# A two-layer decoder trunk on eight cores: normalisation of the gating values and splits of mixed values moved from GpSimd to VectorE

## The chip, the cores and the metric
One Trainium2 chip, eight cores, one program on all of them. The metric is the device time of the slowest core in microseconds (us). A kernel was run three times; a further execution was recorded by the hardware profiler. Engines: PE is TensorE, PEld its weight load, ACT ScalarE, DVE VectorE, POOL GpSimd, SP SyncE, whose queue issues most loads.

## What is computed
The reference has two layers over 1024 positions of width 1024. What follows is the first half of layer 0, in which the change lies:

```
uv = gelu(h[..., :2 * A_WIDTH])                  # h = x @ w_in
v = layer_norm(uv[..., A_WIDTH:], ln_g, ln_b)
s = einsum('gts,bcsgd->bctgd', tril(w_s), v) + b_s      # in chunks of 128 positions
a_out = uv[..., :A_WIDTH] * s                    # spatial gating
b_out = nsa(q, ...)                              # sparse attention, 8 heads
y = concatenate([a_out, b_out]) @ w_out
x = layer_norm(ALPHA * x + y); x = layer_norm(ALPHA * x + swiglu(x))
```

Layer 1 is a convolution module and a second SwiGLU.

## The kernel before
Each core computes 128 positions of its own (TM) and 32 ahead of them (TX is 160) and projects the keys and values of all 1024 positions itself; nothing is exchanged between cores. Every weight comes as a chunk of 128x1024 float32 from HBM into one of the raw buffers (`w_raw`, 4; after the attention also `late_raw`, 5) and is used as two parts: ScalarE casts the high part (`w_hi`, L389), and VectorE or GpSimd subtracts it from the raw values and writes the low part in bf16 (`w_lo`, L398). That subtraction is called a split here. TensorE multiplies by both parts. `plan_stream` says for each chunk which engine splits it (L152), which buffer it takes and what frees it; SP loads a chunk when the split of the one before it in that raw buffer is done.

The order of work on each engine is written out by hand in `tensor_program`, `scalar_program`, `vector_program` and `pool_program`; engines meet in semaphores, and each engine runs its instructions in order. `upto(n)` in one of them issues that engine's share of the splits up to chunk n.

The attention has ten units: for each of two key-value heads four query heads and one unit for the 32 positions ahead of the core's own. In pass `u` of its loop VectorE scales the first part of the probabilities of unit u+1 (`scales`, L1318 and L1323), sums the output of unit u-1 (`outs`, `o_sum`, L1332), adds biases to the scores of unit u+2 (`adds`, L1311), scales the other parts of unit u+1 and adds the rest. ScalarE exponentiates (`exps`, L1067), copies turned probabilities out of PSUM (`turned`, L1077) and casts the high part of outputs (`out_hi`, `cat_r`, L1094; it waits for `o_sum`) and, in the passes of `AT_UNIT`, 2 to 6, of one output weight each. VectorE splits that weight in the middle of the same pass, unless the chunk is GpSimd's.

Beside this runs the gating. `gv_rstd` (L1370, end of pass 1) releases the normalisation of `v_gm`, two tiles of 128x512, on GpSimd (L1624 to L1626). TensorE's `spatial` (L683), in passes 3 and 4, waits for it (`gv_norm`) with all that follows on TensorE. VectorE adds the bias (`mix_f`, L1374), GpSimd multiplies by u (L1632), ScalarE casts the high part in passes 6 and 7 (L1115), and GpSimd writes the bf16 copy `cat_b` and the low part of `cat_r` (L1636, L1638). Then GpSimd splits the output weights 1, 4 and 7, and later writes the diagonals of the convolution. The first output product (`w_out`) needs all of that, and `outputs("w_out")` follows, in which VectorE adds, splits, and sums squares for the layer norm (L1446 to L1460).

Of the kernel before, what the change touches and what calls it, by code (L numbers as in the profile page):

```python
# [28 lines left out]
KT = D // P  # L29
# [11 lines left out]
GROUPS = 4  # L41
# [89 lines left out]
def plan_stream(sems):  # L131
# [7 lines left out]
    for n, item in enumerate(STREAM):  # L139
# [10 lines left out]
        else:  # L150
            c.slot = weights % SLOTS if weights < early else late_slots[(weights - early) % len(late_slots)]
            on_pool = weights < 2 or 12 <= weights < early and weights % 3 == 2  # L152
# [28 lines left out]
def build(nc, a):  # L181
# [707 lines left out]
    MIX_UNIT, MIX_HI_UNIT = (3, 4), (6, 7)  # L889
# [326 lines left out]
    def vector_program(dve):  # L1216
# [136 lines left out]
        for u in range(len(UNITS)):  # L1353
# [6 lines left out]
            if u in AT_UNIT:  # L1360
                upto(after(("w_out", AT_UNIT.index(u))), dve)
# [6 lines left out]
            if u == 1:  # L1368
                dve.wait_ge(gv_sd, 1)
                nc.vector.reciprocal(v_rstd[:], v_rstd[:]).then_inc(gv_rstd, 1)  # L1370
            if u in MIX_UNIT:
                pair = MIX_UNIT.index(u)
                dve.wait_ge(mix_full, pair + 1)
                nc.vector.tensor_tensor(mix_f[:, 2 * pair:2 * pair + 2, :], mix_ps, bs[:, 2 * pair:2 * pair + 2, :],  # L1374
                                        ALU.add).then_inc(mix_f_ok, 1)

# [178 lines left out]
    def pool_program(pool):  # L1555
# [65 lines left out]
        pool.wait_ge(gv_rstd, 1)  # L1621
        for n in range(2):
            x = v_gm[:, n, :]
            pool_wait(nc.gpsimd.tensor_scalar(x, x, v_mean[:, n, 0:1], v_rstd[:, n:n + 1], ALU.subtract, ALU.mult))  # L1624
            pool_wait(nc.gpsimd.tensor_tensor(x, x, gm_gb[:, 0, :], ALU.mult))
            nc.gpsimd.tensor_tensor(x, x, gm_gb[:, 1, :], ALU.add).then_inc(gv_norm, 1)  # L1626

        for pair in range(GROUPS // 2):
            x = mix_f[:, 2 * pair:2 * pair + 2, :]
            pool.wait_ge(u_act, GROUPS)  # L1630
            pool.wait_ge(mix_f_ok, pair + 1)
            nc.gpsimd.tensor_tensor(x, x, u_f[:, 2 * pair:2 * pair + 2, :], ALU.mult).then_inc(mix_u, 1)  # L1632
        for pair in range(GROUPS // 2):
            x, cut = mix_f[:, 2 * pair:2 * pair + 2, :], slice(2 * pair, 2 * pair + 2)
            pool.wait_ge(mix_u, pair + 1)
            nc.gpsimd.tensor_copy(cat_b[:, cut, :], x).then_inc(mix_lo, 1)  # L1636
            pool.wait_ge(mix_hi, pair + 1)
            nc.gpsimd.tensor_tensor(cat_r[:, cut, 1, :], x, cat_r[:, cut, 0, :], ALU.subtract).then_inc(mix_lo, 1)  # L1638

# [10 lines left out]
        upto(after(("w_out", KT - 1)), pool)  # L1650
# [150 lines left out]
```

## Time and profile before

| | us |
|---|---|
| median of three runs (599.25 to 599.73) | 599.53 |
| the profiled execution | 598.95 |
| its span on the slowest core, 7 | 597.2 |
| spans of cores 0 to 6 | 593.1, 590.9, 595.3, 592.8, 595.2, 590.4, 588.9 |

The profile is of core 7. The attention takes about 125 to 208 us of it, the first output products 207 to 224. Clock means the granted TensorE clock as a share of full speed, 2.4 GHz; 0.5 is 1.2 GHz.

### The profile page before, as it was taken

The numbers are of one execution on the slowest core, as the hardware profiler recorded it, in microseconds if no ns is written. First come the engines' busy times: TensorE is split into PE (matmuls) and PEld (weight loads), VectorE is DVE, ScalarE is ACT, GpSimd is POOL, SyncE is SP. The second block draws the span as 40 slices with busy tenths as digits, with TensorE's granted clock in tenths as the row PEclk, the third lists the DMA queues.
The fourth block names the chain that finished last, engine by engine and source line by source line (L and its number), as shares of the span: only waits on it lengthen the run. The fifth ranks groups of instructions, "written<-read, shape, count | busy, mean of one in ns | idle before, by whom it ended". The sixth has DMA issues, their size and how long they took to land.

```text
span 597.2 us, 11592 instructions; the slowest of 8 cores (588.9 to 597.2 us)
## 1 busy us (share of the span) xinstructions
PE 522.2 (87%) x4404; PEld 456.1 (76%) x4404; DVE 456.3 (76%) x957; ACT 362.8 (61%) x677; POOL 77.2 (13%) x103
## 2 busy tenths in 40 slices
PE   5999999869799896999998998797778699997894
PEld 4557897756566596998897997797668699897893
DVE  3663403686756687999996797899987889999695
ACT  4453415578567566677775856633427578887763
POOL 5100000232611310445200000003000000000000
PEclk9999999999798999999998999999899799999998
DMA  7970464776100384688898594353341639999751
GB/s 228 247 248 1 143 147 106 167 156 202 37 2 1 106 263 197 215 275 276 269 316 303 173 321 181 106 176 86 129 140 38 176 118 320 323 346 328 255 183 35
DMA packets 39843, 109.61 MB, mean 184 GB/s; under 512 B 3667, under 2 KB 14803, under 8 KB 39619
## 3 DMA queue, kind: packets, MB, share of 16 engines
q1 hardware_dynamic: 39040, 106.41, 55.9%
q0 software_dynamic: 640, 2.09, 1.2%
q8 instruction: 35, 0.57, 0.4%
q10 hardware_dynamic: 108, 0.38, 0.2%
q14 instruction: 20, 0.16, 0.1%
HBM read 108.26 MB, written 0.60 MB: 182 GB/s over the span
## 4 chain that ended last, share of the span: by engine, by line
DVE 41%; PE 33%; issue 12%; ACT 10%; DMA 3%; SPq 0%; POOL 0%; ACTq 0%; DVEq 0%
DVE w_lo L398 16%; PE ps L629 8%; PE ps L537 5%; PE ps L563 4%; PE ps L636 4%; ACT w_hi L389 3%; DVE late_lo L398 3%; DVE conv_y L1477 2%; PE ps L545 2%; DVE conv_odd L1477 2%; PE ps L740 2%; DVE sum_f L1532 2%; DVE h_f L1539 2%; PE ps L726 2%; PE ps L569 2%
## 5 line engine op out<-in xcount | busy, mean ns | idle before, releaser
L398 DVE TENSOR_TENSOR w_lo<-w_raw,w_hi 128x1024 bf16<-128x1024 f32 x78 | 94.3, 1227 | 24.5 <-ACT w_hi L389 24.2
L389 ACT CAST w_hi<-w_raw 128x1024 fp32r<-128x1024 f32 (+1 forms) x85 | 86.5, 1036 | 18.2 <-PE ps L636 10.9
L398 DVE TENSOR_TENSOR w_lo<-late_raw,w_hi 128x1024 bf16<-128x1024 f32 x75 | 90.9, 1222 | 2.9 <-ACT w_hi L389 2.9
L629 PE MATMUL ps<-act_r,w_hi 128*128 128x320 f32 (+1 forms) x480 | 85.2, 318 | 2.9 <-DVE q_f L1272 2.0
L389 ACT CAST w_hi<-late_raw 128x1024 fp32r<-128x1024 f32 x75 | 77.4, 1042 | 3.8 <-PE ps L636 3.7
L629 PEld LDWEIGHTS ps<-act_r,w_hi 128*128 128x128 f32 (+1 forms) x480 | 71.0, 187 | 3.7 <-DVE q_f L1272 2.4
L629 PE MATMUL ps<-act_r_m,w_hi 128*128 128x256 f32 x352 | 53.4, 293 | 2.4 <-DVE act_r_m L1414 1.6
L629 PE MATMUL ps<-h_r,w_hi 128*128 128x320 f32 (+1 forms) x304 | 49.3, 313 | 6.6 <-ACT w_hi L389 6.2
L1644 POOL TENSOR_SCALAR_AFFINE_SELECT diag<-cols 128x512 f32<-128x512 f32 (+2 forms) x36 | 31.2, 901 | 162.2 <-PE ps L825 113.1
L629 PEld LDWEIGHTS ps<-h_r,w_hi 128*128 128x128 f32 x304 | 44.5, 201 | 8.2 <-ACT w_hi L389 7.6
L629 PEld LDWEIGHTS ps<-act_r_m,w_hi 128*128 128x128 f32 x352 | 46.2, 193 | 2.9 <-issue 1.9
L636 PE MATMUL ps<-act_b,w_lo 128*128 128x160 bf16 (+1 forms) x480 | 42.4, 234 | 6.5 <-DVE w_lo L398 6.5
L636 PEld LDWEIGHTS ps<-act_b,w_lo 128*128 128x128 bf16 (+1 forms) x480 | 32.0, 98 | 13.3 <-DVE w_lo L398 8.8
L825 PE MATMUL ps<-conv_x,diag 128*128 128x128 f32 x242 | 30.3, 286 | 8.7 <-DVE conv_x L1504 4.3
L537 PE MATMUL ps<-x_r,w_hi 128*128 128x512 f32 (+1 forms) x128 | 34.3, 425 | 3.7 <-DVE x_r L395 2.7
L825 PEld LDWEIGHTS ps<-conv_x,diag 128*128 128x128 f32 x242 | 29.2, 201 | 9.4 <-issue 7.4
L537 PEld LDWEIGHTS ps<-x_r,w_hi 128*128 128x128 f32 x128 | 25.9, 211 | 13.1 <-DVE x_r L395 5.5
L1198 ACT ACTIVATE silu_f<-sum_f 128x160 f32<-128x160 f32 (+1 forms) x44 | 14.3, 324 | 31.3 <-DVE sum_f L1532 29.6
L505 PE MATMUL ps<-ident_b 128*128 128x128 bf16 x272 | 22.1, 240 | 8.5 <-DVE rstd L1419 2.9
L726 PE MATMUL ps<-ident,probs 128*128 128x128 f32 (+1 forms) x138 | 24.7, 297 | 5.0 <-DVE probs L1323 5.0
L1077 ACT COPY probs_t<-ps 128x512 f32<-128x512 f32 (+1 forms) x38 | 19.4, 514 | 16.0 <-PE ps L726 15.7
L1129 ACT ACTIVATE square<-res 128x160 f32<-128x160 f32 (+1 forms) x32 | 10.4, 323 | 29.0 <-DVE res L1454 21.7
(244 smaller groups left out, 1054.0 us busy)
## 6 DMA issues: line engine op xcount, KB each, us to landing
w_raw<-in_weights SPq DMA_DIRECT2D x94, 512.0 KB, 5.8
late_raw<-in_weights SPq DMA_DIRECT2D x88, 512.0 KB, 5.7
w_raw<-in_x_t SPq DMA_DIRECT2D x8, 512.0 KB, 5.6
nbias<-bias_scratch SPq DMA_DIRECT2D x6, 512.0 KB, 11.1
w<-in_w SPq DMA_DIRECT2D x1, 1024.0 KB, 8.9
nbias_late<-bias_scratch SPq DMA_DIRECT2D x2, 512.0 KB, 17.0
nbias<-bias_scratch SPq DMA_DIRECT2D x8, 112.0 KB, 9.1
res<-in_x_own POOLq DMA_DIRECT2D x1, 640.0 KB, 8.6
```

The costliest lines, as they stand in the source:

```text
L389: nc.scalar.copy(out, raw).then_inc(hi_done, 1)
L398: e.tensor_tensor(lo_part(c, 0, c.cols), raw, hi_part(c, 0, c.cols), ALU.subtract).then_inc(c.lo[0], 1)
L505: nc.tensor.matmul(ps[:, b, 0:P], ident_b[:], ident_b[:], start=True, stop=True)
L537: nc.tensor.matmul(ps[:, banks[h], 0:n], hi_part(c, k * P, (k + 1) * P), x_r[:, x, k, t0 + h * n:t0 + (h + 1) * n], start=(k == 0 and x == ...
L563: nc.tensor.matmul(out, x_r[:, x, k, t * P:(t + 1) * P], hi_part(c, *cut), start=(k == 0 and x == 0), stop=False)
L629: nc.tensor.matmul(ps[0:m, b, 0:2 * t], hi_part(c, o_, o_ + m), x(k)[0], start=(k == 0), stop=False)
L636: last = nc.tensor.matmul(ps[0:m, b, 0:t], lo_part(c, o_, o_ + m), x(k)[1], start=False, stop=(k == tiles - 1))
L726: last = nc.tensor.transpose(ps[0:w, b, j * P:(j + 1) * P], probs[:, u % 2, c0:c0 + w], ident[:])
L825: last = nc.tensor.matmul(taps_sum(c), diag[c][:, j, :], conv_x[:, c, CONV_W - 1 - j:CONV_W - 1 - j + TM], start=(j == 0), stop=(j == PE_T ...
L1077: last = nc.scalar.copy(probs_t[:, gi % 3, 0:full * P], ps[:, 4 + gi % 2, 0:full * P])
L1477: ins = nc.vector.scalar_tensor_tensor(out=out, in0=x, scalar=w, in1=out, op0=ALU.mult, op1=ALU.add)
L1644: last = nc.gpsimd.affine_select(out=diag[c][:, at:at + n, :], in_=cols[:, t0:t0 + n].unsqueeze(2).broadcast_to([P, n, P]), compare_op=ALU ...
```

## The change
- `plan_stream` gives the output weights 1, 4 and 7 to VectorE; GpSimd keeps `gates` and `u` 2, and the first two weights of all.
- VectorE normalises `v_gm`, the first tile at the end of pass 1, the second at the end of pass 2.
- VectorE multiplies a mixed pair by u right after it added the bias (ends of passes 3 and 4), and writes its low part and bf16 copy at the ends of passes 4 and 5; ScalarE's high part moves from passes 6 and 7 to 4 and 5.
- VectorE's split of an output weight moves from between `outs` and `adds` to the end of the same pass.

```diff
@@ -149,7 +149,7 @@
             c.lo, c.lo_engine, c.slot, c.slot_free = (sems["lo_dve"], n_lo), "dve", None, None
         else:
             c.slot = weights % SLOTS if weights < early else late_slots[(weights - early) % len(late_slots)]
-            on_pool = weights < 2 or 12 <= weights < early and weights % 3 == 2
+            on_pool = weights < 2 or item in (("gates", 0), ("u", 2))
             if on_pool:
                 n_lo_pool += 1
                 c.lo, c.lo_engine = (sems["lo_pool"], n_lo_pool), "pool"
@@ -886,7 +886,7 @@
     assert len(BIAS_BANK) == -(-SEGS // HALF)
     CMP_BANK, KC_BANK, VC_BANK, GT_BANK = (0, 1), 2, 3, 5
 
-    MIX_UNIT, MIX_HI_UNIT = (3, 4), (6, 7)
+    MIX_UNIT, MIX_HI_UNIT = (3, 4), (4, 5)
 
     _first, _second = 2 * HALF, 4 * HALF - TX
     mix_ps = ps[:].rearrange("p b c -> p (b c)")[:, _first:2 * _second - _first].rearrange("p (n c) -> p n c", n=2)[:, :, 0:TX]
@@ -1357,8 +1357,6 @@
                 out_lo(u - 2)
             if u:
                 outs(u - 1)
-            if u in AT_UNIT:
-                upto(after(("w_out", AT_UNIT.index(u))), dve)
             if u + 2 < len(UNITS):
                 adds(u + 2, 0)
             if u + 1 < len(UNITS):
@@ -1368,11 +1366,30 @@
             if u == 1:
                 dve.wait_ge(gv_sd, 1)
                 nc.vector.reciprocal(v_rstd[:], v_rstd[:]).then_inc(gv_rstd, 1)
+                dve.wait_ge(gv_rstd, 1)
+                dve.wait_ge(gm_in, 48)
+            if u in (1, 2):
+                x = v_gm[:, u - 1, :]
+                dve_wait(nc.vector.tensor_scalar(x, x, v_mean[:, u - 1, 0:1], v_rstd[:, u - 1:u], ALU.subtract, ALU.mult))
+                dve_wait(nc.vector.tensor_tensor(x, x, gm_gb[:, 0, :], ALU.mult))
+                nc.vector.tensor_tensor(x, x, gm_gb[:, 1, :], ALU.add).then_inc(gv_norm, 1)
+            if u in MIX_HI_UNIT:
+                pair = MIX_HI_UNIT.index(u)
+                x, cut = mix_f[:, 2 * pair:2 * pair + 2, :], slice(2 * pair, 2 * pair + 2)
+                dve.wait_ge(mix_hi, pair + 1)
+                nc.vector.tensor_tensor(cat_r[:, cut, 1, :], x, cat_r[:, cut, 0, :], ALU.subtract).then_inc(mix_lo, 1)
+                nc.vector.tensor_copy(cat_b[:, cut, :], x).then_inc(mix_lo, 1)
             if u in MIX_UNIT:
                 pair = MIX_UNIT.index(u)
                 dve.wait_ge(mix_full, pair + 1)
                 nc.vector.tensor_tensor(mix_f[:, 2 * pair:2 * pair + 2, :], mix_ps, bs[:, 2 * pair:2 * pair + 2, :],
                                         ALU.add).then_inc(mix_f_ok, 1)
+                dve.wait_ge(u_act, GROUPS)
+                dve.wait_ge(mix_f_ok, pair + 1)
+                x = mix_f[:, 2 * pair:2 * pair + 2, :]
+                nc.vector.tensor_tensor(x, x, u_f[:, 2 * pair:2 * pair + 2, :], ALU.mult).then_inc(mix_u, 1)
+            if u in AT_UNIT:
+                upto(after(("w_out", AT_UNIT.index(u))), dve)
 
         out_lo(len(UNITS) - 2)
         outs(len(UNITS) - 1)
@@ -1618,25 +1635,6 @@
         nc.gpsimd.affine_select(out=ws_t[:], in_=ws_t[:], compare_op=ALU.is_ge, fill=0.0, base=P - 1,
                                 pattern=[[0, GROUPS], [-1, P]], channel_multiplier=-1).then_inc(ws_ok, 1)
 
-        pool.wait_ge(gv_rstd, 1)
-        for n in range(2):
-            x = v_gm[:, n, :]
-            pool_wait(nc.gpsimd.tensor_scalar(x, x, v_mean[:, n, 0:1], v_rstd[:, n:n + 1], ALU.subtract, ALU.mult))
-            pool_wait(nc.gpsimd.tensor_tensor(x, x, gm_gb[:, 0, :], ALU.mult))
-            nc.gpsimd.tensor_tensor(x, x, gm_gb[:, 1, :], ALU.add).then_inc(gv_norm, 1)
-
-        for pair in range(GROUPS // 2):
-            x = mix_f[:, 2 * pair:2 * pair + 2, :]
-            pool.wait_ge(u_act, GROUPS)
-            pool.wait_ge(mix_f_ok, pair + 1)
-            nc.gpsimd.tensor_tensor(x, x, u_f[:, 2 * pair:2 * pair + 2, :], ALU.mult).then_inc(mix_u, 1)
-        for pair in range(GROUPS // 2):
-            x, cut = mix_f[:, 2 * pair:2 * pair + 2, :], slice(2 * pair, 2 * pair + 2)
-            pool.wait_ge(mix_u, pair + 1)
-            nc.gpsimd.tensor_copy(cat_b[:, cut, :], x).then_inc(mix_lo, 1)
-            pool.wait_ge(mix_hi, pair + 1)
-            nc.gpsimd.tensor_tensor(cat_r[:, cut, 1, :], x, cat_r[:, cut, 0, :], ALU.subtract).then_inc(mix_lo, 1)
-
         def diagonals(c):
             for at in range(0, PE_TAPS[c], 4):
                 n = min(4, PE_TAPS[c] - at)
@@ -1647,7 +1645,6 @@
                                                pattern=[[0, n], [-1, P]], channel_multiplier=1)
             last.then_inc(diag_ok, 1)
 
-        upto(after(("w_out", KT - 1)), pool)
         pool.wait_ge(late_in, 16)
         pool.wait_ge(lin_full, STEP["gate0", 1] + 1)
         for c in range(KT - 1):
```

VectorE, passes 1 and 2, as a piece of the difference between before and the change (unchanged rows around it; `v_gm` are the gating values, `probs` the probabilities, `o_sum` the output sum):

```order
 L1311 ISA probs,low<-ps,nbias_c 128x64
 L1311 ISA low 128x1
-L1370 RECIPROCAL v_rstd<-v_rstd 128x2
+L1368 RECIPROCAL v_rstd<-v_rstd 128x2
+L1373 TENSOR_SCALAR v_gm<-v_gm,v_mean,v_rstd 128x512
+L1374 TENSOR_TENSOR v_gm<-v_gm,gm_gb 128x512
+L1375 TENSOR_TENSOR v_gm<-v_gm,gm_gb 128x512
 L1318 RECIPROCAL inv<-den 128x1
 L1323 TENSOR_SCALAR probs<-probs,inv,gates_m 128x1024
 L1332 TENSOR_TENSOR o_sum<-ps,o_odd 64x128
-L398 TENSOR_TENSOR w_lo<-w_raw,w_hi 128x1024
 L1311 ISA probs,low<-ps,nbias 128x896
```

Three operations on the first tile come in ahead of the scaling and the sum of pass 2, and the split between that sum and the additions is gone.

VectorE, end of pass 4 and head of pass 5:

```order
 L1311 ISA probs,low<-ps,nbias_c 128x64
 L1311 ISA low 128x1
-L1374 TENSOR_TENSOR mix_f<-ps,bs 128x320
+L1380 TENSOR_TENSOR cat_r<-mix_f,cat_r 128x2x160
+L1381 CAST cat_b<-mix_f 128x320
+L1385 TENSOR_TENSOR mix_f<-ps,bs 128x320
+L1390 TENSOR_TENSOR mix_f<-mix_f,u_f 128x320
+L398 TENSOR_TENSOR w_lo<-w_raw,w_hi 128x1024
 L1318 RECIPROCAL inv<-den 128x1
 L1323 TENSOR_SCALAR probs<-probs,inv,gates_m 128x1024
```

The low part of the first pair, the product of the second and the split now stand ahead of the scaling with which pass 5 begins.

VectorE in `outputs("w_out")`, from the second product's sum on, before:

```order
L398 TENSOR_TENSOR w_lo<-w_raw,w_hi 128x1024
L1449 TENSOR_TENSOR res<-res,ps 128x160
L1454 TENSOR_TENSOR res<-res,ps 128x160
L1460 SCALAR_TENSOR_TENSOR res<-res,shift 128x160
L1449 TENSOR_TENSOR res<-res,ps 128x160
```

and with the change, the same place:

```order
L398 TENSOR_TENSOR w_lo<-w_raw,w_hi 128x1024
L1466 TENSOR_TENSOR res<-res,ps 128x160
L1471 TENSOR_TENSOR res<-res,ps 128x160
L1477 SCALAR_TENSOR_TENSOR res<-res,shift 128x160
L398 TENSOR_TENSOR w_lo<-w_raw,w_hi 128x1024
L1466 TENSOR_TENSOR res<-res,ps 128x160
```

The split of the eighth output weight, GpSimd's before, stands between the sums of the second and the third product.

## Rows read from the trace of the kernel before

**Rows 1.** The page, part 1: busy us, share of the span, instructions.
```profile
PE 522.2 (87%) x4404; PEld 456.1 (76%) x4404; DVE 456.3 (76%) x957; ACT 362.8 (61%) x677; POOL 77.2 (13%) x103
```

**Rows 2.** GpSimd's timeline: start, us, engine, line, what [idle before <-releaser].
```profile
152.84 2.40 POOL L1624 TENSOR_SCALAR v_gm<-v_gm,v_mean,v_rstd 128x512 f32<-128x512 f32 x1
...
156.92 1.33 POOL L1626 TENSOR_TENSOR v_gm<-v_gm,gm_gb 128x512 f32<-128x512 f32 x1
...
193.81 4.92 POOL L398 TENSOR_TENSOR w_lo<-w_raw,w_hi 128x1024 bf16<-128x1024 f32 x2
214.40 2.39 POOL L398 TENSOR_TENSOR w_lo<-w_raw,w_hi 128x1024 bf16<-128x1024 f32 x1 [15.67 <-ACT w_hi L389]
```

**Rows 3.** TensorE's timeline: the first spatial matmuls.
```profile
158.51 0.77 PE L683 MATMUL ps<-ws_t,v_gm 128*128 128x128 f32 x2 [2.39 <-DVE low L1311]
```

**Rows 4.** Windows of core 7; the first line names the columns.
```profile
core 7: us, PE busy (x) PEld busy (x) DVE busy (x) ACT busy (x) POOL busy (x), PEclk, DMA share, GB/s
158.51:165.00 6.49, 6.49 (x29) 4.72 (x29) 2.25 (x8) 0.59 (x1) 0.86 (x1) 0.52 0.00 0
181.00:187.00 6.00, 5.47 (x36) 3.87 (x32) 4.17 (x12) 4.85 (x12) 1.27 (x2) 0.72 0.00 0
187.00:193.00 6.00, 6.00 (x51) 4.25 (x49) 3.92 (x13) 3.81 (x10) 0.02 (x1) 1.00 0.01 3
```

**Rows 5.** The first of these windows on core 0, same columns.
```profile
158.51:165.00 6.49, 6.49 (x56) 4.73 (x57) 2.56 (x9) 3.05 (x6) 0.86 (x1) 1.00 0.01 3
```

**Rows 6.** VectorE's timeline, attention and first output products.
```profile
147.59 0.16 DVE L1318 RECIPROCAL inv<-den 128x1 f32<-128x1 f32 x1 [0.51 <-ACT probs L1067]
...
148.63 0.28 DVE L1332 TENSOR_TENSOR o_sum<-ps,o_odd 64x128 f32<-64x128 f32 x1
...
152.84 1.13 DVE L1323 TENSOR_SCALAR probs<-probs,inv,gates_m 128x640 f32<-128x640 f32 x2
...
155.64 1.35 DVE L1339 TENSOR_TENSOR cat_r<-o_sum,cat_r 128x128 fp32r<-128x128 f32 x1
...
157.05 0.27 DVE L1332 TENSOR_TENSOR o_sum<-ps,o_odd 64x128 f32<-64x128 f32 x1
...
168.53 0.28 DVE L1332 TENSOR_TENSOR o_sum<-ps,o_odd 64x128 f32<-64x128 f32 x1
...
176.82 0.46 DVE L1332 TENSOR_TENSOR o_sum<-ps,o_odd 64x64 f32<-64x64 f32 x2
178.54 1.23 DVE L398 TENSOR_TENSOR w_lo<-w_raw,w_hi 128x1024 bf16<-128x1024 f32 x1 [1.26 <-ACT w_hi L389]
...
183.82 0.27 DVE L1332 TENSOR_TENSOR o_sum<-ps,o_odd 64x128 f32<-64x128 f32 x1
185.87 1.22 DVE L1311 CUSTOM_DVE_ANT_0 probs<-ps,nbias_late 128x1024 f32<-128x1024 f32 x1 [1.78 <-PE ps L699]
...
187.21 0.84 DVE L1323 TENSOR_SCALAR probs<-probs,inv,gates_m 128x640 f32<-128x640 f32 x2
...
188.85 0.08 DVE L1311 DVE_READ_ACCUMULATOR2_ANT low<- 128x1 f32 x1
...
191.92 0.28 DVE L1332 TENSOR_TENSOR o_sum<-ps,o_odd 64x128 f32<-64x128 f32 x1
...
194.61 4.17 DVE L1323 TENSOR_SCALAR probs<-probs,inv,gates_m 128x640 f32<-128x640 f32 x2
...
200.77 0.28 DVE L1332 TENSOR_TENSOR o_sum<-ps,o_odd 64x128 f32<-64x128 f32 x1
...
214.88 2.09 DVE L1460 SCALAR_TENSOR_TENSOR res<-res,shift 128x160 f32<-128x160 f32 x1
```

**Rows 7.** ScalarE's timeline in pass 2.
```profile
148.95 0.30 ACT L1094 CAST cat_r<-o_sum 128x128 fp32r<-128x128 f32 x1 [0.92 <-DVE o_sum L1332]
...
151.48 0.19 ACT L1067 ACTIVATION_READ_ACCUMULATOR probs<-probs,low 128x1 f32 x1
```

**Rows 8.** The waits of SP, the queue of loads: us in total, times, longest.
```profile
SPq L449 <- POOL w_lo L398: 50.4, 4, 44.1
```

## The prediction

> **What bounds the kernel now.** I read the page's shares first: VectorE is busy 76% of the span and GpSimd 13% [rows 1]. Then the spans of the cores, which stand in the table: the slowest, core 7, ends at 597.2, core 0 at 593.1. The profiled execution took 598.95, so 1.75 lie around core 7's span; the median of the three runs is 599.53, 0.6 above it. My sum is made against the 597.2, and its difference is taken off the median.
>
> Then the timeline of GpSimd [rows 2], for its six normalising instructions hold up TensorE: the last ends at 156.92 + 1.33 = 158.25, and TensorE, idle 2.39 us, starts the spatial matmuls at 158.51 [rows 3]. The row names VectorE's accumulator read as releaser, but `spatial` waits on `gv_norm` and not for that. Behind that gap the granted clock is 0.52 for 6.49 us [rows 4], mostly the lower level of 1.2 GHz; core 0, with the same gap, kept 1.00 there [rows 5]. A second such stretch lies at 181 to 187 (mean 0.72, 1.7 us lost), when TensorE had waited again; at 187 to 193 it is full and busy throughout [rows 4].
>
> Last, VectorE's timeline through the ten units of the attention [rows 6]. The start of `o_sum` (L1332) is a mark in each pass of the loop: 148.63 in pass 2, for unit 1, then 157.05, 168.53, 176.82, 183.82, 191.92, and 200.77 in pass 8, for unit 7; I call them marks 1 to 7. What stands at the end of pass 2 lies between marks 1 and 2, and so on. Two rows tell of stalls: two scalings of 640 and 64 elements took 4.17 us at 194.61, where a pair takes 0.84, and end at 198.78, when GpSimd's two splits (193.81, 4.92 long) end [rows 2, 6]; and an L1460 of 160 elements, 0.3 by the prices below, took 2.09 at 214.88, until just after GpSimd's split of 214.40 ended. So an instruction of GpSimd with two inputs from SBUF holds up VectorE until it is over.
>
> **Prices on VectorE.** A subtraction of 1024 elements with both inputs in SBUF takes 1.23, a pair of scalings of 640 and 64 elements 0.84 [rows 6]. So half a normalisation (512 elements: one scaling 0.5, two two-input operations of 0.65, 0.05 of wait) is 1.85. Bounds: 1.5, if all three went at the scaling's rate, and 2.2, with twice that wait and 0.1 more each. Multiplying 320 elements: 0.5. The low part of a mixed pair with its cast: 0.7 (0.4 to 0.9). A split 1.15 (starts follow each other 0.08 sooner than durations say). A unit's own VectorE work: 185.87 to 188.93 is 3.1; the reciprocal and scaling ahead of the mark 1.0 (147.59 to 148.63); the sum 0.2; together 4.3. ScalarE needs 2.7 from its `cat_r` cast, which waits for `o_sum`, over the split of a weight to the end of its exponentials (148.95 to 151.67) [rows 7].
>
> **The change mark by mark (core 7).**
> - Mark 1: the first half of the normalisation, 1.85, stands ahead of it, where VectorE was idle 0.51 [rows 6]. +1.4.
> - 1 to 2, now 8.4. The wait for `w_hi` and the split leave their place between `o_sum` and the additions, so that the second scaling waits for ScalarE alone, 3.0 after the mark, not 4.0: -1.0. GpSimd's holding (1.35 for a 128-element `cat_r` operation that should take 0.3, and some 0.3 on a pair of scalings) goes: -1.3. The second half and the split come in ahead of the next mark: +3.0. Together 9.1: +0.7.
> - 2 to 3, now 11.5, with TensorE's gap and the half clock in it. The normalised values are ready at the end of pass 2, some 1.6 before 158.5, and VectorE's own work sets the pace: 4.3 + 0.95 (bias and product) + 1.15 (split) = 6.4: -5.1. On a core whose clock stayed full, 3.1 of this (6.49 x 0.48) were never lost: -2.0.
> - 3 to 4, now 8.3: 0.3 to ScalarE, 2.7, its cast of the mixed pair 0.4, then 1.9 of scaling and additions, 0.7 low part, 0.95, the split 1.15, 1.0, 0.3: 9.3. +1.0. Here the split costs more than it did, since `o_sum` stands behind it and ScalarE behind `o_sum`, in order.
> - 4 to 5, now 7.0: the same without bias and product: 8.7. +1.7.
> - 5 to 6, now 8.1. No `cat_r` cast waits here. VectorE needs 5.5; TensorE, full 6.0 of 6.0 at 187 to 193 [rows 4], more. I take 6.3, between that 5.5 and the 7.0 of the shortest interval now: -1.8.
> - 6 to 7, now 8.85: without the hold of 3.3 (4.17 - 0.84) 5.5, less than TensorE's 6.3; it is late by then and catches up in part, so 5.85: -3.0.
> - From mark 7 on, +0.3. In `outputs("w_out")` the L1460 gets 1.8 back and the eighth split costs 1.15: -0.65; VectorE sets the pace there.
>
> Sum: 1.4 + 0.7 - 5.1 + 1.0 + 1.7 - 1.8 - 3.0 + 0.3 - 0.65 = **-5.5 on core 7, -2.4 on a core of full clock**. At nothing: the loads of the last three weights, which wait up to 44.1 us for GpSimd's split [rows 8], start 13 to 30 us sooner, at the ends of passes 3 to 5, but their casts come after the attention in either case; if that cover went, they would still be there earlier. ScalarE's casts of the mixed pairs move two passes ahead, unchanged in number. GpSimd is left nothing until its diagonals, which wait for `gate0`.
>
> By that, core 7 would end at 591.7 and core 0 at 590.7, the ends of eight cores close together. But the lower clock falls again. After the change TensorE waits in pass 5 (some 0.7 for the scaling behind the split, then 2 for the turned probabilities): more than at 178 to 182 now. I give back 2 us of the 5.5 for a longer stretch on whichever core is last: between 1.4, if one like 158 to 165 (3.1) takes the place of the 1.7 that is there, and 3.1, if it comes on top. **Forecast: -3.5, that is 596.0.**
>
> Not every overlap holds VectorE up. Its pair of scalings at 152.84 began together with GpSimd's scaling of 2.40 us and took 1.13 instead of 0.84 [rows 2, 6]: 0.3 lost, which is what I count. The Trainium skill, SBUF — State Buffer, section Who interferes with whom, has it that a VectorE scaling in a two-port mode and any GpSimd instruction exclude each other for the whole length of the one that starts first. By that rule some 2.1 more would lie in this interval for the change to win, and the sum would be -7.6; the row decides, and the term stays -1.3.
>
> **Rivals.**
> - B, the common part alone: the half clock of 158 to 165 goes, but a stretch as long falls in passes 5 and 6 on the last core. For it: the wait there is the longest left. Then -2.4, with 0.5 of longer stretch: 597.6.
> - C, no change: what VectorE is freed of (3.3 + 1.3 + 1.8 in holds) it takes on again (3.7 normalisation, 1.0 products, 1.4 low parts, 3.45 splits). For it: VectorE works without a gap from mark 2 to 3, and the +1.0 and +1.7 may be as much in the next passes. Against: 2.39 of TensorE's wait goes in any case. That GpSimd still splits as before is ruled out by the order. 599.5.
> - D, slower: the round from `o_sum` over ScalarE's in-order queue back to VectorE sets every pass to the end. The intervals 5 to 6 and 6 to 7 would then take 8.7 like 4 to 5, not 6.3 and 5.85: +5.2 against the sum. On core 7 that leaves -0.3; on a core that now ends near 595 and has full clock at 158, -2.4 + 5.2 = +2.8. It decides once those two intervals sum to over 16.5. 601.0. Against: behind mark 5 no `cat_r` cast waits for the sum, and behind mark 6 ScalarE has no weight and VectorE no split.
>
> For D speaks also a rule of the Trainium skill, Perfetto Trace Analysis, section Optimizing Scalar/DVE Operations: where VectorE is saturated, moving some work to ScalarE or even GpSimd may make sense; this change moves it the other way, onto the engine at 76%. The same sentence warns that the port shared with GpSimd may undo the gain, and in this trace the holds sum to 6.4 us.
>
> **How the numbers follow.** Forecast 0.45, B 0.25, C 0.16, D 0.14. A measurement of this kernel tells 0.2%, 1.2 us, from no change. Faster is the forecast and nearly all of B (0.67), same is C and the rest of B (0.19), slower D (0.14). The range begins at core 7's full 5.5 with the normalisation and low parts at their lower bounds (1.3 less): 592.7; it ends at 600.5, which takes in C and B and leaves out most of D.
>
> **What would show it.** Right: `gv_norm` complete before 157.3, so TensorE's gap before `ps<-ws_t,v_gm` under 1.5 us and clock 1.00 behind it on nearly all cores; marks 3 to 5 at 9.3 and 8.7; no L1323 above 1.3 us; mark 7 about 5 sooner on core 7 and 2 sooner on the others. Wrong: the intervals 5 to 6 and 6 to 7 over 8, half clock over 7 us in the attention on the last core, or `w_out` starting where it did.

## The result, and the profile after

| | before | change |
|---|---|---|
| median, us (fastest to slowest) | 599.63 (599.25 to 601.56, four runs) | 594.17 (593.05 to 594.59, four runs) |
| profiled execution / span of its slowest core | 598.95 / 597.2 (core 7) | 594.2 / 592.5 (core 3) |
| its spans, cores 0 to 7 | in the table of before | 587.4, 590.3, 590.3, 592.5, 589.4, 591.4, 590.5, 592.3 |

The ratio is 0.9908 (95%: 0.989 to 0.9925), 5.5 us or 0.9% faster; forecast were 3.5. The page of the change, part 1, against [rows 1]: VectorE is as busy as before, with 15 instructions more, GpSimd lost 24 us, TensorE nothing.

```profile
PE 522.6 (88%) x4404; PEld 457.7 (77%) x4404; DVE 456.5 (77%) x972; ACT 362.6 (61%) x677; POOL 53.1 (9%) x88
```

VectorE took on work of 10.1 us (the sum of the durations below and of their like) and did not get busier, mostly because it lost its holds, the instructions that had stretched beside one of GpSimd. Its timeline on core 3 shows both, against [rows 6]:

```profile
start us, us, engine line op out<-in xcount [idle before <-releaser]
145.91 0.55 DVE L1373 TENSOR_SCALAR v_gm<-v_gm,v_mean,v_rstd 128x512 f32<-128x512 f32 x1
146.49 0.69 DVE L1374 TENSOR_TENSOR v_gm<-v_gm,gm_gb 128x512 f32<-128x512 f32 x1
147.21 0.69 DVE L1375 TENSOR_TENSOR v_gm<-v_gm,gm_gb 128x512 f32<-128x512 f32 x1
...
148.86 0.28 DVE L1332 TENSOR_TENSOR o_sum<-ps,o_odd 64x128 f32<-64x128 f32 x1
...
158.01 0.28 DVE L1332 TENSOR_TENSOR o_sum<-ps,o_odd 64x128 f32<-64x128 f32 x1
...
164.34 0.28 DVE L1332 TENSOR_TENSOR o_sum<-ps,o_odd 64x128 f32<-64x128 f32 x1
...
167.62 0.17 DVE L1318 RECIPROCAL inv<-den 128x2 f32<-128x2 f32 x1 [1.73 <-ACT probs L1067]
...
169.46 0.49 DVE L1380 TENSOR_TENSOR cat_r<-mix_f,cat_r 128x320 fp32r<-128x320 f32 x1
169.86 0.32 DVE L1381 CAST cat_b<-mix_f 128x320 bf16<-128x320 f32 x1
...
173.49 0.46 DVE L1332 TENSOR_TENSOR o_sum<-ps,o_odd 64x64 f32<-64x64 f32 x2
...
192.00 0.84 DVE L1323 TENSOR_SCALAR probs<-probs,inv,gates_m 128x640 f32<-128x640 f32 x2
...
210.38 0.32 DVE L1477 SCALAR_TENSOR_TENSOR res<-res,shift 128x160 f32<-128x160 f32 x1
210.62 1.22 DVE L398 TENSOR_TENSOR w_lo<-w_raw,w_hi 128x1024 bf16<-128x1024 f32 x1
```

Half a normalisation takes 1.91, until the reciprocal at 147.82. The pair of scalings that took 4.17 takes 0.84, the 160-element operation that took 2.09 takes 0.32. The kernel before has more such rows than I had read; on its core 7:

```profile
12.20 2.68 DVE L394 CAST x_b<-w_raw 128x1024 bf16<-128x1024 f32 x1 [2.77 <-ACT x_r L389]
...
147.79 0.81 DVE L1323 TENSOR_SCALAR probs<-probs,inv,gates_m 128x1024 f32<-128x1024 f32 x1
150.23 1.49 DVE L398 TENSOR_TENSOR w_lo<-w_raw,w_hi 128x1024 bf16<-128x1024 f32 x1 [1.31 <-ACT w_hi L389]
...
174.85 1.47 DVE L1323 TENSOR_SCALAR probs<-probs,inv,gates_m 128x1024 f32<-128x1024 f32 x1
```

The split at 150.23 takes 1.23 elsewhere and the scaling at 174.85 takes 0.81, so the holds that the change removes sum to 7.4, not 6.4. The cast at 12.20 takes 0.69 elsewhere; it stood beside GpSimd's first splits, which the change leaves alone, and was not held in the change's execution. These 2.0 of the busy time are chance and none of the change's work.

The `o_sum` rows are marks 1 to 4 (5 to 7 are at 181.80, 189.67 and 195.93). The first spatial matmuls start without a wait, on TensorE's timeline, against [rows 3]; the second and third, waits in pass 5, matter below:

```profile
157.01 0.38 PE L683 MATMUL ps<-ws_t,v_gm 128*128 128x128 f32 x2
...
173.38 0.63 PE L726 MATMUL ps<-ident,probs 128*128 128x128 f32 x4 [0.69 <-DVE probs L1323]
175.90 0.43 PE L740 MATMUL ps<-probs_t,v_sel_win 128*64 128x128 f32 x2 [1.89 <-ACT probs_t L1079]
```

Windows of core 3, against [rows 4]. Behind the spatial product the clock is now 1.00. A stretch at 1.2 GHz lies ahead of it, around 154, and one behind the wait of 1.89, at 178 to 184:

```profile
core 3: us, PE busy (x) PEld busy (x) DVE busy (x) ACT busy (x) POOL busy (x), PEclk, DMA share, GB/s
151.90:157.00 5.10, 4.76 (x29) 3.42 (x28) 4.94 (x12) 4.92 (x12) 0.00 (x0) 0.67 0.02 5
157.01:163.50 6.49, 6.49 (x57) 4.73 (x56) 6.31 (x18) 3.40 (x9) 0.00 (x0) 1.00 0.29 81
176.80:184.00 7.20, 6.89 (x34) 4.99 (x34) 5.77 (x16) 5.76 (x15) 0.00 (x0) 0.53 0.24 73
184.00:190.00 6.00, 6.00 (x52) 4.19 (x51) 4.64 (x14) 3.06 (x7) 0.00 (x0) 1.00 0.01 3
```

All eight cores have a stretch at 1.2 GHz behind that wait. On cores 3, 5 and 7 the mean clock from 174 to 186 is 0.72, which is 6.7 us at 0.5 and the rest at 1.00; on the five others it is 0.86, 3.4 us at 0.5, as on core 6:

```profile
174.00:186.00 12.00, 10.05 (x69) 6.96 (x71) 10.00 (x31) 9.51 (x25) 0.00 (x0) 0.86 0.30 86
```

The intervals between marks, read from VectorE's timelines of all eight cores (us; where cores differ, the range; mark 0 is the `o_sum` of pass 1, ahead of mark 1):

| interval | before | predicted (core 7) | change |
|---|---|---|---|
| 0 to 1 | 7.58; cores 1 and 4: 7.25, 7.09 | 9.0 | 9.02; core 7: 8.87 |
| 1 to 2 | 8.42 | 9.1 | 9.15 |
| 2 to 3 | 8.68; cores 4, 7, 2: 10.14, 11.48, 12.13 | 6.4 | 6.34 |
| 3 to 4 | 8.29 | 9.3 | 9.15 |
| 4 to 5 | 6.99 | 8.7 | 8.32 |
| 5 to 6 | 6.6 to 8.1 | 6.3 | 6.1 to 6.3; cores 3, 5, 7: 7.6 to 7.9 |
| 6 to 7 | 8.85 | 5.85 | 6.26 |
| 7 to the first `w_out` matmul | 6.13 | +0.3 | 6.47 |
| from there to the first norm subtraction | 22.2; core 2: 23.1 | -0.65 | 21.4 to 22.0 |

Since the time is that of the last of eight cores, I also use the **mean span of the eight cores**, over all executions of a kernel, beside the last core's. In some executions of most kernels a pair of neighbouring cores or more ran at a mean clock under 0.94 and ended up to 9 us later, in a few far more; they are left out of these means, and stay in the medians and ratios below, which is why the two can differ.

### The profile page after: what moved, and what is told of

It reads as the page before. It is cut to its first block, busy times and chain, and to the rows that moved or that the text cites. A ratio compares the mean times of both kernels' runs of the same rounds, so it can differ in the third digit from the quotient of the medians.

```text
span 592.5 us, 11593 instructions; the slowest of 8 cores (587.4 to 592.5 us)
## 1 busy us (share of the span) xinstructions
PE 522.6 (88%) x4404; PEld 457.7 (77%) x4404; DVE 456.5 (77%) x972; ACT 362.6 (61%) x677; POOL 53.1 (9%) x88
## 3 DMA queue, kind: packets, MB, share of 16 engines
q0 software_dynamic: 640, 2.09, 1.5%
## 4 chain that ended last, share of the span: by engine, by line
DVE 41%; PE 32%; issue 11%; ACT 10%; DMA 5%; POOL 0%; ACTq 0%; DVEq 0%
DVE w_lo L398 16%; PE ps L629 9%; DMA w_raw<-in_x_t 4%; PE ps L563 4%; PE ps L636 4%; ACT w_hi L389 3%; PE ps L740 3%; DVE late_lo L398 3%; PE ps L537 3%; DVE conv_y L1494 3%; PE ps L545 2%; DVE conv_odd L1494 2%; PE ps L726 2%; DVE sum_f L1549 2%; DVE h_f L1556 2%
## 5 line engine op out<-in xcount | busy, mean ns | idle before, releaser
L398 DVE TENSOR_TENSOR w_lo<-w_raw,w_hi 128x1024 bf16<-128x1024 f32 x81 | 97.7, 1223 | 15.9 <-ACT w_hi L389 15.5
L1642 POOL TENSOR_SCALAR_AFFINE_SELECT diag<-cols 128x512 f32<-128x512 f32 (+2 forms) x36 | 30.0, 867 | 234.3 <-PE ps L636 119.7
L740 PE MATMUL ps<-probs_t,v_sel_win 128*64 128x128 f32 x256 | 24.6, 299 | 5.2 <-ACT probs_t L1079 3.1
L636 PE MATMUL ps<-act_b_m,w_lo 128*128 128x128 bf16 x352 | 26.9, 222 | 1.4 <-DVE w_lo L398 1.4
```

The source lines that it names most:

```text
L398: e.tensor_tensor(lo_part(c, 0, c.cols), raw, hi_part(c, 0, c.cols), ALU.subtract).then_inc(c.lo[0], 1)
L636: last = nc.tensor.matmul(ps[0:m, b, 0:t], lo_part(c, o_, o_ + m), x(k)[1], start=False, stop=(k == tiles - 1))
L740: last = nc.tensor.matmul(ps[at % 2 * DH:(at % 2 + 1) * DH, b, 0:P], v, probs_t[0:w, gi % 3, j * P:(j + 1) * P], start=(at < 2), stop=(at ...
L1642: last = nc.gpsimd.affine_select(out=diag[c][:, at:at + n, :], in_=cols[:, t0:t0 + n].unsqueeze(2).broadcast_to([P, n, P]), compare_op=ALU ...
```

## Experiments

Each kernel's ratio is to the kernel before. "Mean" and "last" are the difference in the mean span of the cores, and in the mean span of the last core, to the kernel before of the same series of runs (594.2 to 595.0 and 597.4 to 598.3). "Counted" is how many executions these two rest on, of all. The expectations of e6 and e10 count the passes from 1, so that their passes 5 to 8 are the passes 4 to 7 of the loop; the text counts as the prediction does.

| | median | ratio (95%) | mean | last | counted |
|---|---|---|---|---|---|
| the change again, e5 | 594.53 | 0.991 (0.9885 to 0.9935) | -4.6 | -5.3 | 6 of 6 |
| e1 without the normalisation | 599.67 | 0.9992 (0.996 to 1.0025) | -2.3 | -2.6 | 6 of 12 |
| e2 without the mixed values | 593.46 | 0.9906 (0.9877 to 0.9935) | -5.8 | -6.3 | 8 of 10 |
| e3 before + three splits | 596.88 | 0.9954 (0.9932 to 0.9977) | -3.3 | -3.1 | 8 of 12 |
| e4 splits in mid-pass | 594.76 | 0.9929 (0.9902 to 0.9955) | -4.2 | -5.1 | 7 of 12 |
| e6 change + filling | 593.48 | 0.9888 (0.9864 to 0.9911) | -5.7 | -6.7 | 6 of 6 |
| e7 e1 + filling | 599.07 | 0.9955 (0.9928 to 0.9983) | -4.7 | -5.5 | 5 of 12 |
| e8 e2 + filling | 592.62 | 0.9874 (0.9849 to 0.99) | -6.7 | -7.5 | 5 of 6 |
| e9 before + normalisation | 598.68 | 0.9986 (0.9971 to 1.0) | -1.5 | -0.9 | 12 of 12 |
| e10 change, parts late | 592.84 | 0.9891 (0.9873 to 0.9909) | -5.5 | -6.8 | 5 of 5 |
| e11 e8, splits in mid-pass | 593.56 | 0.9895 (0.9879 to 0.9911) | -5.8 | -6.6 | 5 of 5 |
| e12 e10 + filling | 592.27 | 0.987 (0.9833 to 0.9906) | -6.0 | -7.5 | 6 of 6 |

**The parts, one by one.** e3 is the kernel before with the three splits on VectorE, at their old place behind `o_sum`; the second line takes their place in GpSimd's queue away.

```diff
-            on_pool = weights < 2 or 12 <= weights < early and weights % 3 == 2
+            on_pool = weights < 2 or item in (("gates", 0), ("u", 2))
...
-        upto(after(("w_out", KT - 1)), pool)
```

> The kernel before with one part of the change alone: the output weights 1, 4 and 7 are split by VectorE, at the old place between the sum and the additions. Theory 1: the 3.3 us in the interval 6 to 7 and 1.1 net in the output products go, the splits in passes 3 and 6 cost up to 2.5 each with their wait for the high part, in part beside a wait that is there: 2 to 3 us faster than before, 596.6 to 597.6. Theory 2: 599 or slower.

Interval 6 to 7 went from 8.85 to 6.26 on every core and the way from the first `w_out` matmul to the norm from 22.2 to 21.4 on most; the intervals up to mark 5 are as before. Interval 5 to 6 rose to 9.3 on two cores that were at 1.2 GHz for over 6 us between 176 and 186. Even so this part, mostly the two holds, is worth 3.3 us of the mean span, more than any other.

e9 is the kernel before with the normalisation alone moved: its six instructions leave GpSimd and stand in VectorE's loop where the change has them.

> The kernel before with only the normalisation moved to VectorE. Theory (the normalisation on GpSimd costs by the lower clock behind TensorE's gap, on a part of the cores): the two halves lengthen intervals 0 to 1 and 1 to 2 by 1.4 and 1 to 1.5, the gap of 2.4 ahead of the spatial product goes, interval 2 to 3 is 6.3 to 6.6 on all cores (8.7 to 12.1 before), interval 6 to 7 keeps its 8.85, and the time is 1.5 to 2.5 us below the kernel before, ratio 0.996 to 0.9975. Rival (the two halves cost what the gap gives back, whatever the clock): ratio 0.9995 to 1.001.

The ratio fell between the two expectations, and its interval reaches 1.0. Interval 1 to 2 grew by 0.26 only, to 8.68; 2 to 3 fell to 6.7 to 6.9 on five cores. But these same five ran at 1.2 GHz in passes 5 and 6: interval 5 to 6 was 9.2 to 9.4, against 6.57 on the three others, which had lost time to 1.2 GHz sooner, up to 163 (interval 2 to 3: 8.0 to 8.4). The windows of core 0, first where TensorE waits, then behind that:

```profile
core 0: us, PE busy (x) PEld busy (x) DVE busy (x) ACT busy (x) POOL busy (x), PEclk, DMA share, GB/s
172.30:176.30 4.00, 2.53 (x20) 1.50 (x19) 2.77 (x5) 3.95 (x12) 0.00 (x0) 0.98 0.00 0
176.30:184.30 8.00, 7.57 (x38) 5.36 (x38) 5.74 (x20) 4.77 (x12) 1.26 (x2) 0.58 0.00 0
```

And the windows of one of the three, core 4, over the same part of the pass:

```profile
core 4: us, PE busy (x) PEld busy (x) DVE busy (x) ACT busy (x) POOL busy (x), PEclk, DMA share, GB/s
177.00:185.00 8.00, 6.10 (x49) 4.22 (x50) 6.49 (x16) 7.95 (x20) 0.93 (x2) 1.00 0.00 0
```

So one wait of TensorE was removed, and the lower clock came behind the next one, on the cores that had lost least to it in interval 2 to 3.

e1 is the change with GpSimd normalising again: the six instructions are back at their old place, and gone from VectorE.

> The change with one part undone: GpSimd normalises the gating values again; products, low parts and all splits stay with VectorE. Theory 1 (most of the gain is GpSimd's two splits that held VectorE for 3.3 us in pass 7, and the rest the gap before the spatial matmuls, paid for in part with VectorE's time): TensorE's gap of some 2.4 us before the spatial matmuls is back, VectorE is freed of 2 x 1.9 us in passes 1 and 2, these nearly cancel: within 1.3 us of the change, 593.5 to 595.8. Theory 2 (the gain is the normalisation alone, with the half clock behind the gap): at least four of the five us are lost again, 598 or more.

I had expected little, and the mean span says 2.3 of the change's 4.6 is gone, between the two theories. (The median of all twelve executions, 599.67, would be theory 2's, but half of them are not counted; the counted ones have a median of 596.6.) The reason is in interval 2 to 3: 7.27 on cores 0 and 3, 9.2 on core 1, 10.0 on four and 10.8 on core 6. To tell whether the gap costs or the clock behind it, e7 is e1 with 36 unused matmuls, whose results nothing reads, between the logits and the spatial product.

```diff
+        def fill(n):
+            for _ in range(n):
+                nc.tensor.matmul(ps[:, 7, 3 * P:4 * P], ident_b[:], ident_b[:], start=False, stop=False)
...
+            if u == 5:
+                fill(36)
             if mixed:
                 spatial(MIX_UNIT.index(u - 2))
```

> The change with GpSimd normalising again, and 36 unused matmuls in TensorE's gap of 2.7 us ahead of the first spatial product. It tells the gap from the lower clock behind it. If the lower clock behind the gap is what the normalisation on GpSimd cost (theory), it is 1.00 here on all eight cores behind 158, interval 2 to 3 is 7.3 on all cores instead of 9.2 to 10.8 on six of them, and the time is 594.0 to 596.5, ratio 0.990 to 0.995. If the wait for the normalised values alone costs (rival), the time stays at e1's 599.7, ratio 0.999.

e1 on core 4, TensorE's timeline at the spatial product:

```profile
156.08 0.77 PE L683 MATMUL ps<-ws_t,v_gm 128*128 128x128 f32 x2 [2.70 <-POOL v_gm L1636]
```

and its windows behind it (columns as above):

```profile
156.08:163.00 6.92, 6.92 (x33) 5.09 (x33) 5.29 (x14) 0.85 (x2) 0.00 (x0) 0.56 0.00 0
```

e7 on core 4, the filling and the same product:

```profile
153.41 2.18 PE L691 MATMUL ps<-ident_b 128*128 128x128 bf16 x36
156.09 0.49 PE L683 MATMUL ps<-ws_t,v_gm 128*128 128x128 f32 x2 [0.49 <-POOL v_gm L1642]
```

and its windows:

```profile
156.09:163.00 6.91, 6.91 (x57) 5.10 (x58) 6.05 (x17) 3.05 (x6) 0.00 (x0) 1.00 0.07 16
```

The spatial product starts no sooner. The clock behind it is 1.00 on all eight cores instead of 0.56 on this one, TensorE does 57 matmuls instead of 33 in the same time, and interval 2 to 3 is 7.10 on all eight. The mean span is that of the change itself (590.3 and 590.4, same series), although GpSimd still normalises. Its median of 599.07 is over all twelve executions; the five counted ones have a median of 595.2, against 594.5 for e5. The wait still lengthens interval 2 to 3 from 6.34 to 7.10, but VectorE's freed time pays for that (marks 0 to 3: 24.1 in e7, 24.5 in the change). So **what the normalisation on GpSimd had cost, on balance, was the clock behind the wait, not the wait**.

e2 is the change with products and low parts of the mixed values on GpSimd, and the high parts in passes 6 and 7, all as before.

> The change with another part undone: GpSimd multiplies the mixed pairs and writes their low parts, ScalarE's high part is back in passes 6 and 7; normalisation and all splits stay with VectorE. Theory 1: the intervals 2 to 3, 3 to 4 and 4 to 5 lose 0.5, 1.2 and 0.7 us of VectorE's work and ScalarE's cast of 0.4 us twice leaves them; that work was on the path, so it is 1.5 to 2.5 us faster than the change, 591.7 to 592.7. Theory 3 (GpSimd idle is what matters, any work on it holds VectorE up): 594 or slower, with a scaling of VectorE over 1.3 us beside GpSimd's products.

Intervals 3 to 4 and 4 to 5 are 8.17 and 7.32, each 1.0 shorter than in the change. Interval 5 to 6 is 5.68 on the two cores that kept their clock, 6.8 to 7.2 on five and 8.26 on core 1. The time, 593.5, lies between the two theories, as the lower clock took back a part. The mean span is 1.2 below e5's: this part of the change costs. e10 tells its work from its place: it is the change with one line as it was.

```diff
-    MIX_UNIT, MIX_HI_UNIT = (3, 4), (4, 5)
+    MIX_UNIT, MIX_HI_UNIT = (3, 4), (6, 7)
```

> The change with the high and low parts of the mixed values made in passes 7 and 8 again (by ScalarE and VectorE) instead of 5 and 6; the products stay where the change has them. If ScalarE's cast and VectorE's wait for it in passes 5 and 6 cost the 1 us each that e2 won in intervals 3 to 4 and 4 to 5 (theory), these are 8.1 to 8.4 and 7.3 to 7.6, the intervals 5 to 6 and 6 to 7 take 0.3 to 0.8 more, and the time is 0.5 to 1.3 us below the change. Rival: what e2 won is VectorE's time for products and low parts, wherever they stand, and then the time is within 0.4 us of the change's.

The intervals are 8.15 and 7.33: VectorE still does all the work of the change, and the time is e2's (-5.5 and -5.8 in the mean, -6.8 and -6.3 on the last core). So the cost is the place. In passes 4 and 5 ScalarE's cast of a mixed pair stands in its queue ahead of the exponentials that VectorE waits for; ScalarE's timeline of the change, core 3, pass 4:

```profile
164.66 0.30 ACT L1094 CAST cat_r<-o_sum 128x128 fp32r<-128x128 f32 x1 [1.11 <-DVE o_sum L1332]
164.87 1.05 ACT L389 CAST w_hi<-w_raw 128x1024 fp32r<-128x1024 f32 x1
165.82 0.45 ACT L1115 CAST cat_r<-mix_f 128x320 fp32r<-128x320 f32 x1
166.18 0.25 ACT L1079 COPY probs_t<-ps 64x128 f32<-64x128 f32 x1
166.33 0.83 ACT L1067 ACTIVATE probs<-probs,low 128x640 f32<-128x640 f32 x1
```

Its 0.36, and 0.64 of low parts on VectorE (169.46 to 170.10 there), are the 1.0. Two passes later the same pieces cost 0.9 in interval 5 to 6 and 0.2 in 6 to 7 (e12 against e6, both below), 1.1 instead of 2.0.

e4 is the change with the splits between `o_sum` and the additions again. It tested whether a split at the end of a pass, which puts `o_sum` and ScalarE's queue behind it, is what rival D feared.

> The change with its last part undone: VectorE's split stands between the sum and the additions again, everything else as in the change. Theory 1: the wait of 1.3 us for the high part comes back ahead of the additions and the split leaves the way to the next sum; the two weigh about the same: within 1 us of the change, 593.2 to 595.2. Theory 4 (the place of the split is what wins, since VectorE no longer waits for the high part): 597 or slower.

Intervals 1 to 2, 3 to 4 and 4 to 5 are 0.5, 0.5 and 0.7 shorter, and 2 to 3 is 6.5 to 7.9 with the stretch of 154 longer. The mean and the last core are within the spread of the change's. The place of the splits decides nothing that these runs can tell, in either direction.

**Holding the clock in pass 5.** e6 is the change with 8 and 24 unused matmuls where TensorE waited 0.69 and 1.89 us.

```diff
+            if n == 2 and u in (5,):
+                fill(8)
             if gi + 2 < 4 * len(UNITS):
                 turn_group((gi + 2) // 4, (gi + 2) % 4)
+            if n == 2 and u in (5,):
+                fill(24)
```

> The change, plus 8 and 24 unused matmuls in pass 6 (unit 5), where TensorE waits 0.7 and 1.9 to 2.6 us before 174 to 176. Theory: this wait is what brings the lower clock of 174 to 182 with it, and the lower clock costs 1.5 us in interval 5 to 6 on three of eight cores. Then the granted clock stays at 1.00 there, interval 5 to 6 is 6.1 on all cores, and the time is 0.5 to 1.5 us below the change's. Rival: the slower clock there is hidden behind VectorE and the three cores are late for another reason: the time within 0.5 us of the change's. Second rival: the filling itself delays TensorE, 0.5 to 1 us slower.

The change without it, in the same series:

> The change itself once more, beside the next three kernels on the same chip. All theories: ratio to the kernel before 0.989 to 0.9925, the intervals between marks 9.15, 6.34, 9.15, 8.3, 6.1 to 7.9, 6.26, TensorE at 1.2 GHz from about 174 to 182 on some cores for longer than on others.

It came as expected; interval 5 to 6 is 6.1 to 6.5 on six cores, 7.23 on core 6 and 7.62 on core 7. The windows of core 7 in e5:

```profile
173.00:183.00 10.00, 8.11 (x41) 5.46 (x39) 6.78 (x19) 8.59 (x22) 0.00 (x0) 0.66 0.30 95
```

and in e6:

```profile
173.00:183.00 10.00, 8.98 (x89) 6.70 (x86) 8.04 (x23) 8.48 (x23) 0.00 (x0) 1.00 0.28 77
```

With the filling all eight cores have 5.34 and 5.95 in the last two intervals, where they had 6.1 to 7.6 and 6.26: the lower clock had cost 0.8 us on the best core too, which was at 1.2 GHz for 3.4 us, and that I had not expected. That is 1.6 on average over the cores, and the output products give 0.2; 0.7 is lost again behind the first norm (367.9 from there to the end, in e5 367.2), so that 1.1 remains in the mean span.

**Versions that beat both.** e8 is e2 with the filling, e11 is e8 with the splits in mid-pass, e12 is e10 with the filling.

> The candidate to beat both: the change with the products and low parts of the mixed values on GpSimd again (as e2) and the filling of e6. In e2 marks 2 to 5 came 2.2 us sooner, of which interval 5 to 6 gave back about 1 on cores at the lower clock. Theory: with the clock held that is kept, 591.5 to 593, ratio 0.986 to 0.989. Rival: the end of the attention is set elsewhere (TensorE's own work in the last units), and the time is e2's, 593.5, ratio 0.9906.

> e8 with the splits between o_sum and the additions again, as in e4. In e4 this place made intervals 3 to 4 and 4 to 5 shorter by 0.5 and 0.7, and interval 1 to 2 by 0.5. Theory: the same here on top of e8, 591.0 to 592.0, ratio 0.985 to 0.987. Rival: the later stretch gives it back, as TensorE's work sets it or the late weights do, and the time is e8's 592.6 within 0.4.

> The change with the parts of the mixed values late (e10) and the filling of e6: the whole of the change's work stays on VectorE. In e10 the two cores without a lower clock at 174 to 180 had interval 5 to 6 at 6.27, the six others 7.06 to 7.2. Theory: with the filling all eight have 6.27 or less and the time is 0.3 to 1.0 us below e10, 591.9 to 592.6, ratio 0.986 to 0.9885, as good as e8. Rival: what is won there is given back between the first w_out product and the first normalisation (22.3 us on the two cores that came first, 21.4 on the others), and the time is e10's 592.8.

In e8 and e12 all eight cores agree from mark 2 to mark 7 (e8: 6.1, 8.17, 7.33, 5.67, 6.26; e12: 6.34, 8.15, 7.33, 6.28, 6.15), the times are 592.6 and 592.3, and their intervals overlap: **e12 has the lowest median that was measured, 1.3% below the kernel before and about 2 us below the change**. Their intervals of the ratio still touch the change's (0.989 to 0.9925); what sets them apart is the mean span, 1.4 to 2.1 below e5's. Whether GpSimd or VectorE makes the mixed values can't be told apart in the time. e11 met neither theory nor rival: at 593.56 it is 0.9 slower than e8, in the median and in the mean. Interval 1 to 2 is 0.5 shorter than e8's and 3 to 4 and 4 to 5 together 0.2, but 5 to 6 is 6.54 on all eight cores at full clock, 0.9 more than e8's 5.67, so the later stretch does give it back; and cores 1 and 4, at 1.2 GHz from 154 to 162, took 8.4 in interval 2 to 3.

The parts add up to about the whole, in the mean span: the splits -3.3 (e3), the normalisation -2.3 (e1 against e5), the mixed values +1.2 (e2 against e5) are -4.4 together, and the change has -4.6 in e5 and -4.1 in its first runs.

## Why the prediction was right, and where its size was off

**Direction and path: right.** Most steps came within 0.2 us: mark 1 (+1.4 predicted, +1.44 measured on most cores, +1.3 on core 7), 1 to 2 (+0.7, +0.73), 2 to 3 on core 7 (-5.1, -5.15), 3 to 4 (+1.0, +0.86), the last way to `w_out` (+0.3, +0.34). The `w_out` stage gave 0.2 to 0.8, and 1.4 on core 2 (0.65 predicted), and 2 to 3 on a core of full clock 2.3 (2.0). Two were off by 0.4: 4 to 5 is +1.3, not +1.7, and 6 to 7 is -2.6, not -3.0, as TensorE, busy throughout at clock 1.00, takes 6.26 there; e6, with no stretch at 1.2 GHz ahead of it, has 5.95.

One step was right by luck: 5 to 6 at 6.3. The five cores that have 6.1 to 6.3 were at 1.2 GHz for 3.4 us, which was not in the 6.3; with the clock held (e6) it is 5.34, under the 5.5 that I took for VectorE's own need.

**The term that was mis-sized: "I give back 2 us of the 5.5."** The stretch at 1.2 GHz did come, in the pass and behind the wait that were named, at 174 to 184. On cores 3, 5 and 7 it made interval 5 to 6 longer by 1.5 to 1.7 than on the five others, where it was half as long. The sign of being wrong that I had named, half clock over 7 us in the attention on the last core, showed too: core 3 has 3.4 us at 152 to 158 and 6.7 at 176 to 184, and core 7 before had as much (6.7 and 3.4). It was a bad sign to choose, for what a stretch costs depends on who sets the pace in it: the one at 152 to 158 costs nothing now. Against the clock held (e6) these three cores lose 2.3 to 2.5 in that interval and the others 0.8 to 1.0. The size of the whole was off because I charged the stretch against one core of one execution, core 7 with the worst clock before, and took the cores as else alike. What the time follows is the last of eight cores, and all the executions show how it moved:

| | mean span of the cores | standard deviation over cores | last core above the mean |
|---|---|---|---|
| before (69 executions) | 594.5 | 2.4 | 3.4 |
| change (10 executions) | 590.4 | 1.7 | 2.3 |
| e6 | 589.3 | 1.6 | 2.3 |

The mean fell by 4.1, and 1.0 more came because the cores lie closer together: before, a core could lose up to 3.5 us behind the gap at 158 (12.13 against 8.68), now no more than 1.7 in interval 5 to 6. The marks account for 2.6 of the 4.1: that is what the way from mark 0 to the first norm lost on average over the cores in the two profiled executions (85.8 to 83.1). The mean span of the profiled execution of before was itself 593.0, under the 594.5 of all, and no other trace of that kernel was kept, so where the other 1.5 lies is not shown. In the two profiled executions, core 7's way from mark 0 to the first norm was 88.1, that of the last core now is 84.0: -4.1, against my -3.5. The rest of the 4.7 between the two spans is that this core passed mark 0 1.2 earlier and lost 0.6 after the norm, neither of which the change touches. The range, 592.7 to 600.5, held 594.2.

**The rivals.** B had the common part alone and a stretch as long as the old one. The stretch came, 6.7 us as before; what B had wrong is its price. It cost 1.7 at most against the cores with half of it, and 2.3 to 2.5 against a held clock (e6), where the old one cost up to 3.5; the time is 3.4 under B's 597.6. C, that VectorE takes on again what it is freed of, is half true: its busy time is 456.5, before 456.3, and chance had a part in that (the 2.0 of the cast at 12.20). But the holds had stood on the path, and the time fell; how much of the new work fell into time in which VectorE had waited was not measured by itself. D is refuted: intervals 5 to 6 and 6 to 7 add up to 12.4 to 14.1, under the 16.5 from which it decides, and in e4 the place of the splits is worth no more than 0.4 in the mean span.

**What I costed wrongly by not costing it.** "ScalarE's casts of the mixed pairs move two passes ahead, unchanged in number" stood under the edits at nothing, while its 0.4 was in the sums of two intervals; put together with the low parts it was 2.0 us on the path, and undoing it alone (e10) gave 0.9 us in the mean span and 1.5 on the last core. A prediction by parts, not by marks, would have named it as the piece of the change that speaks against it.

**Holds, and the choice of engine.** The hold by GpSimd's instructions with two inputs was real: without them 4.17 became 0.84 and 2.09 became 0.32. GpSimd's scaling beside VectorE's held up little, as I took it from the row of 1.13 [rows 6]: interval 1 to 2 came out at 9.15, predicted 9.1. One more pair of rows shows it. GpSimd's first scaling ran from 147.19 to 149.27, and VectorE's scaling of 1024 elements at 147.79, shown above, lay wholly inside it and took 0.81, as it does in the change, where GpSimd is idle:

```profile
147.19 2.08 POOL L1624 TENSOR_SCALAR v_gm<-v_gm,v_mean,v_rstd 128x512 f32<-128x512 f32 x1 [5.56 <-DVE v_rstd L1370]
149.35 1.28 POOL L1625 TENSOR_TENSOR v_gm<-v_gm,gm_gb 128x512 f32<-128x512 f32 x1
150.72 2.13 POOL L1626 TENSOR_TENSOR v_gm<-v_gm,gm_gb 128x512 f32<-128x512 f32 x1
```

By the rule of the Trainium skill, SBUF — State Buffer, section Who interferes with whom, interval 1 to 2 would have been 7.0, and the sum -7.6; the measurement decides against it here. Moving the splits onto VectorE, at 76% busy, gave the most of all parts (e3, -3.3), and for the mixed values the engine made no difference (e8 and e12). The Trainium skill, Perfetto Trace Analysis, section Optimizing Scalar/DVE Operations, which spoke for D with its advice to take work off a saturated VectorE, is borne out in the warning of its next sentence, on the port that the two share, instead.

## What to carry to other kernels

Ask of each wait of TensorE what clock the matmuls behind it get, on every core: here a wait of 2.4 to 2.7 us on all cores cost 3 us on some, and unused matmuls in it gave that back without the wait being shorter (e7, e6). Where the time is that of the last of several cores, read the sum on all of them and over all executions, since an edit that makes them alike wins beyond its mean. And cost a step that only changes its place in an in-order queue by what stands behind it in that queue: one such step was worth more than the choice of engine for the same work.

## What the runs showed of the hardware that was not expected

- The stretch at 1.2 GHz moves when a wait does. With the wait at 158 taken away by moving the normalisation alone (e9), a loss of 2.7 us came some 20 us later on five cores, and not on the three that had lost 1.3 to 1.7 in interval 2 to 3.
- With the normalisation on VectorE TensorE is at 1.2 GHz for a while ahead of the spatial product, somewhere from 150 to 158 (0.67 in the window of core 3 above), on all eight cores of the profile of the change and on three of the same kernel in e5. It costs nothing: VectorE sets the pace there, and interval 1 to 2 is 9.15 on every core of both. Where it lasted 6.7 us instead of 3.4, it did cost: interval 2 to 3 is 8.0 to 8.4 on the three cores of e9, 6.7 to 6.9 on the others.
- In e9 interval 1 to 2 is 8.68, where I expected 9.4 to 9.9: 1.9 of new work lengthened it by 0.26. The holds that went with GpSimd's normalisation account for it: the split at 150.23 took 1.49 and now 1.23, the pair of scalings 1.13 and 0.84, the `cat_r` operation 1.35 and 0.28, 1.6 together. The prediction had only the last two.
- A hold runs both ways. GpSimd's addition at 150.72, in the rows above, began under VectorE's split of 150.23 and took 2.13, where its multiplication of the same size at 149.35 took 1.28.
- Where the 0.7 us goes that e6 loses after the first norm, and why some executions have pairs of neighbouring cores at a lower clock, stays open. Of e7 only five of twelve executions are counted, of e5, e6 and e8 on the same chip seventeen of eighteen; whether e7's kernel brings such pairs was not tested, and by its ratio over all executions (0.9955) it wins half of what the change does. In the profile of e3 such a pair, cores 6 and 7, lost its 7 us behind the first norm, far from the stretch that the kernels change: core 7 was at 0.76 to 0.85 from 310 to 470.
